# Another order for three token mixers: decay rows and logits ahead, three projections behind the normed keys, attention rows of the output product early

### What is the reference?

```python
def second_block(x, ...):
    for l in range(DEPTH_2):                       # 2 layers
        h = rmsnorm(x, g_mix_pre[l])
        (a_q, a_k, a_v, a_z, a_b, a_a, b_q, b_k, b_v, b_qi, b_ki, b_wi,
         c_q, c_f, c_i, c_g) = jnp.split(h @ w_in[l], SPLIT_POINTS, axis=-1)
        o_a = gated_deltanet(a_q, a_k, a_v, a_z, a_b, a_a, ...)   # width 512
        o_b = dsa_attention(b_q, b_k, b_v, b_qi, b_ki, b_wi)      # width 256
        o_c = hgrn2(c_q, c_f, c_i, c_g, ...)                      # width 256
        mix = jnp.concatenate([o_a, o_b, o_c], axis=-1) @ w_out[l]
        x = x + rmsnorm(mix, g_mix_post[l])
        ...                                                       # feed-forward part

def gated_deltanet(q, k, v, z, b, a, conv_w, a_log, dt_bias, norm_g):
    qkv = jax.nn.silu(causal_depthwise_conv(jnp.concatenate([q, k, v], -1), conv_w))
    ...
    q = l2norm(to_chunks(q, ...)) * (DN_DHEAD ** -0.5)
    k = l2norm(to_chunks(k, ...))
    G = jnp.cumsum(gate_chunks(g), axis=-1)
    decay = jnp.exp(jnp.where(causal, G[..., :, None] - G[..., None, :], -jnp.inf))
    M = jnp.where(strict, beta[..., :, None] * (k k^T) * decay, 0.0)
    T = triangular_solve(eye + M, eye, ...)
    ...

def dsa_attention(q, k, v, qi, ki, wi):            # the 64 best keys of each query
    ...
    p = jax.nn.softmax(logits, axis=-1)            # logits = q k^T * SA_DHEAD ** -0.5
    ...
```

### What was edited?

The change alters the order of the work, and no operation of it. On TensorE the decay rows (G, Gb, bb) come after the first key tile, before the second; the last key tile and the first value tile follow, then the square sums and the logits, then the second value tile. The products of normed keys and the transposes kt come next; cf, Z of level 0, cq, ci and the transposes vt follow in this order. VectorE and ScalarE follow: the decay arguments stand between the convolutions of queries and keys, the logits of the first half stand ahead of the norming, the softmax sums stand ahead of the levels. At the end, the six banks from oam to the first two output tiles are taken at once, and the products of `cat` rows 4 and 5 for the first token half run while TensorE used to wait for squares.

```diff
@@ TensorE
-                for name in ("aq", "ak", "av"):
-                    by_feature(slab3(name), name, 0, 4, h)
...
-                pe.wait_ge(S("qkv_steps"), due("qkv_steps", 1))
-                for g in range(4):
-                    tiles(ph3, ("l2", g), ...)
-                w = slab3("cqf")
-                by_feature(w, "cq", 0, 2, h)
-                by_feature(w, "cf", 256, 2, h)
+                def pair_of(w, key, c0, K=KT):
+                    tiles(ph3, key, [(half(i), lambda k, f=i: w[:, k, c0 + f * P:c0 + (f + 1) * P], h) for i in range(2)], K)
+                by_feature(slab3("aq"), "aq", 0, 4, h)
...
+                pair_of(w_ak, ("ak", 0), 0)
                 pe.wait_ge(S("g_ready"), due("g_ready", 1))
                 b = ph3.bank(pe, "G")
...
+                pair_of(w_ak, ("ak", 1), 256)
...
+                pair_of(w_av, ("av", 0), 0)
+
+                pe.wait_ge(S("qkv_steps"), due("qkv_steps", 1))
+                for g in range(4):
+                    tiles(ph3, ("l2", g), ...)
                 ph3.freed(pe, ("bq", 0))
                 for t in range(TT):
                     pairs_by_rows("lg", qb, kbb, t)
+                pair_of(w_av, ("av", 1), 256)
...
                 pe.wait_ge(S("qk_normed"), due("qk_normed", 2))
...
                 for t in range(TT):
                     turn(("kt", t), [kn[:, h_, at(t)] for h_ in range(DNH)])
-                for t in range(TT):
-                    turn(("vt", t), [vn[:, h_, at(t)] for h_ in range(DNH)])
-
+                w = slab3("cqf")
+                pair_of(w, ("cf", 0), 256)
                 for g in range(2):
                     pe.wait_ge(S("B_ready"), due("B_ready", g + 1))
                     turn(("Z", 0, g), [BT[0][:, 2 * g + i, t, :] for i in range(2) for t in range(TT)])
+                pair_of(w, ("cq", 0), 0)
...
                 tiles(ph3, "ci", ...)
+                pe.wait_ge(S("qkv_steps"), due("qkv_steps", 2))
+                for t in range(TT):
+                    turn(("vt", t), [vn[:, h_, at(t)] for h_ in range(DNH)])
...
+                b_oam = [ph3.bank(pe, ("oam", g)) for g in range(2)]
+                b_oc, b_ocm = ph3.bank(pe, "oc"), ph3.bank(pe, "ocm")
+                b_out = [ph3.bank(pe, ("out", 0, j)) for j in range(2)]
+
+                def attended(j, tiles_):
+                    w = slab3("out", j)
+                    for i in tiles_:
+                        for k in (4, 5):
+                            mm(PS[:, b_out[j], th(i)], w[:, k, th(i)], cat[:, k, th(0)], start=(i == 0 and k == 4), stop=False,
+                               skip_group_check=True)
+
+                ph3.freed(pe, "ob")
+                attended(0, range(4))
                 pe.wait_ge(S("oa_squares"), due("oa_squares", 1))
...
+                attended(1, range(2))
                 pe.wait_ge(S("oc_squares"), due("oc_squares", 1))
...
+                attended(1, range(2, 4))
                 pe.wait_ge(S("oa_ready"), due("oa_ready", 1))
@@ VectorE
-                conv_tiles(0, "aq")
-                conv_tiles(1, "ak")
-                dve.sem_inc(S("conv_ready"), 1)
-                conv_tiles(2, "av")
-                dve.sem_inc(S("conv_ready"), 1)
...
+                for g in range(2):
+                    conv_tile(0, "aq", g)
                 b = ph3.read(dve, "G")
...
                     ins.then_inc(S("DT_arg"), 1)
+                for g in range(2):
+                    conv_tile(1, "ak", g)
+                dve.sem_inc(S("conv_ready"), 1)
...
+                conv_tile(2, "av", 0)
...
+                logits(0)
+                dve.wait_ge(S("l2_ready"), due("l2_ready", 1))
...
+                logits(1)
                 for g in range(2):
                     b = ph3.read(dve, ("kk", g))
                     V.tensor_tensor(z4(MT, g), PS[:, b, :], z4(MT, g), ALU.mult).then_inc(psum_free[b], 1)
...
+                conv_tile(2, "av", 1)
+                dve.sem_inc(S("conv_ready"), 1)
...
+                for t in range(TT):
+                    soften(t)
...
```

More of the change, by code:

```diff
@@ L64 @@
     "decay_exps": 4,
-    "qkv_steps": 3,
+    "qkv_steps": 2, "l2_ready": 1,
     "dt_steps": 3,
@@ L996, in _ @@
                     pairs_by_rows("is", qi, kii, t)
-                for name in ("aq", "ak", "av"):
-                    by_feature(slab3(name), name, 0, 4, h)
-                    last_unit3[where3[(name, 0)]] = (name, 1)
-                pe.wait_ge(S("qkv_steps"), due("qkv_steps", 1))
-                for g in range(4):
-                    tiles(ph3, ("l2", g), [(half(i), lambda k: C("ones"), lambda k, f=2 * g + i: sc3[:, f, :])
-                                           for i in range(2)], 1)
-                w = slab3("cqf")
-                by_feature(w, "cq", 0, 2, h)
-                by_feature(w, "cf", 256, 2, h)
-                last_unit3[where3[("cqf", 0)]] = ("cf", 0)
+                def pair_of(w, key, c0, K=KT):
+                    tiles(ph3, key, [(half(i), lambda k, f=i: w[:, k, c0 + f * P:c0 + (f + 1) * P], h) for i in range(2)], K)
+                by_feature(slab3("aq"), "aq", 0, 4, h)
+                last_unit3[where3[("aq", 0)]] = ("aq", 1)
+                w_ak, w_av = slab3("ak"), None
+                pair_of(w_ak, ("ak", 0), 0)
                 pe.wait_ge(S("g_ready"), due("g_ready", 1))
@@ L1021, in _ @@
                                                for i in range(2) for t in range(TT)], 1)
+                pair_of(w_ak, ("ak", 1), 256)
+                last_unit3[where3[("ak", 0)]] = ("ak", 1)
+                w_av = slab3("av")
+                pair_of(w_av, ("av", 0), 0)
+                pe.wait_ge(S("qkv_steps"), due("qkv_steps", 1))
+                for g in range(4):
+                    tiles(ph3, ("l2", g), [(half(i), lambda k: C("ones"), lambda k, f=2 * g + i: sc3[:, f, :])
+                                           for i in range(2)], 1)
                 ph3.freed(pe, ("bq", 0))
@@ L1025, in _ @@
                     pairs_by_rows("lg", qb, kbb, t)
+                pair_of(w_av, ("av", 1), 256)
+                last_unit3[where3[("av", 0)]] = ("av", 1)
                 pe.wait_ge(S("qk_normed"), due("qk_normed", 2))
                 qn, kn, vn = cs[:, 0:4, :], cs[:, 4:8, :], cs[:, 8:12, :]
-                at = lambda t: slice(t * P, (t + 1) * P)
                 quads = lambda f: [(slice((2 * i + t) * P, (2 * i + t + 1) * P), *f(i, t)) for i in range(2) for t in range(TT)]
@@ L1041, in _ @@
                     turn(("Z", 0, g), [BT[0][:, 2 * g + i, t, :] for i in range(2) for t in range(TT)])
+                pair_of(w, ("cq", 0), 0)
+                last_unit3[where3[("cqf", 0)]] = ("cq", 0)
                 w = slab3("cig")
                 tiles(ph3, "ci", [(slice(t * HG, (t + 1) * HG), *by_tok(w, 0, HG, t)) for t in range(TT)], KT)
+                pe.wait_ge(S("qkv_steps"), due("qkv_steps", 2))
+                for t in range(TT):
+                    turn(("vt", t), [vn[:, h_, at(t)] for h_ in range(DNH)])
                 for lv in range(1, 6):
@@ L1157, in _ @@
                     last.then_inc(psum_full, 1)
+                b_oam = [ph3.bank(pe, ("oam", g)) for g in range(2)]
[9 more added lines that the diff above has]
+                attended(0, range(4))
                 pe.wait_ge(S("oa_squares"), due("oa_squares", 1))
                 for g in range(2):
-                    tiles(ph3, ("oam", g), [(half(i), lambda k: C("ones"), lambda k, f=2 * g + i: sc3[:, f, :])
-                                            for i in range(2)], 1)
+                    for i in range(2):
+                        last = mm(PS[:, b_oam[g], half(i)], C("ones"), sc3[:, 2 * g + i, :], start=True, stop=True)
+                    last.then_inc(psum_full, 1)
                 pe.wait_ge(S("Sh_ready"), due("Sh_ready", 1))
                 pe.wait_ge(S("qdec2_ready"), due("qdec2_ready", 1))
-                b = ph3.bank(pe, "oc")
+                b = b_oc
                 for i in range(2):
@@ L1177, in _ @@
                 last.then_inc(psum_full, 1)
+                attended(1, range(2))
                 pe.wait_ge(S("oc_squares"), due("oc_squares", 1))
-                tiles(ph3, "ocm", [(half(i), lambda k: C("blk"), lambda k, i=i: sc3[:, 6 + i, :]) for i in range(2)], 1)
-                ph3.freed(pe, "ob")
+                for i in range(2):
+                    last = mm(PS[:, b_ocm, half(i)], C("blk"), sc3[:, 6 + i, :], start=True, stop=True)
+                last.then_inc(psum_full, 1)
+                attended(1, range(2, 4))
                 pe.wait_ge(S("oa_ready"), due("oa_ready", 1))
@@ L1193, in out_unit @@
                     w = slab3("out", j)
-                    b = ph3.bank(pe, ("out", t, j))
+                    b = ph3.bank(pe, ("out", t, j)) if t else b_out[j]
                     for i in range(4):
@@ L1197, in out_unit @@
                             between()
-                        for k in range(KT):
```

(73 more changed lines are left out.)

### What did one profiled run look like?

One profiled execution on the slowest core, in us unless ns is written; L12 is line 12 of the kernel. 1 busy time (PEld: TensorE's weight loads), 2 busy tenths in 40 slices (PEclk: granted clock), 3 DMA queues, 4 the chain that ended last, 5 costly groups with the idle time before them and its releaser, 6 DMA issues.

```text
span 1855.8 us, 22876 instructions
## 1 busy us (share of the span) xinstructions
PE 1760.0 (95%) x9896; PEld 1333.0 (72%) x9896; DVE 620.3 (33%) x1266; ACT 283.5 (15%) x436; POOL 65.1 (4%) x74
## 2 busy tenths in 40 slices
PE   6999899979999999999798989999999898999997
PEld 2437798864554545444687979988898797998887
DVE  2007513121111101011276634444047664454403
ACT  2003302020000000000124321000011432200001
POOL 4000000000000000000001200000000121000000
PEclk8999999979999999999999999999999999999999
DMA  9763213727999999998352022544334202245340
GB/s 347 281 241 134 94 51 131 268 98 292 429 428 426 429 428 426 428 428 355 109 182 91 1 91 91 178 140 147 148 110 171 102 1 91 92 142 175 138 151 31
DMA packets 116703, 375.64 MB, mean 202 GB/s; under 512 B 12714, under 2 KB 62226, under 8 KB 101136
## 3 DMA queue, kind: packets, MB, share of 16 engines
q1 hardware_dynamic: 115236, 373.54, 52.5%
q0 software_dynamic: 1216, 0.89, 0.2%
q10 hardware_dynamic: 172, 0.05, 0.0%
HBM read 373.41 MB, written 1.05 MB: 202 GB/s over the span
## 4 chain that ended last, share of the span: by engine, by line
PE 47%; DVE 3%; ACT 1%; issue 0%; DVEq 0%
PE PS L549 28%; PE PS L1257 6%; PE PS L1224 3%; PE PS L1199 3%; PE PS L1266 2%; PE PS L950 1%; PE PS L959 1%; DVE arena L2423 0%; PE PS L913 0%; PE PS L942 0%; DVE ring L2268 0%; PE PS L929 0%; PE PS L1076 0%; DVE ring L2262 0%; PE PS L1155 0%
## 5 line engine op out<-in xcount | busy, mean ns | idle before, releaser
L549 PE MATMUL PS<-arena,ring 128*128 128x256 f32 (+1 forms) x2624 | 587.7, 386 | 2.7 <-DMA ring<-in_w_in_dram 1.7
L549 PEld LDWEIGHTS PS<-arena,ring 128*128 128x128 f32 x2624 | 498.3, 190 | 88.0 <-issue 17.4
L836 PE MATMUL PS<-ring,arena 128*64 128x512 f32 x1024 | 225.3, 593 | 7.9 <-DMA ring<-in_moe_w_dram 6.8
L836 PEld LDWEIGHTS PS<-ring,arena 128*64 128x64 f32 x1024 | 74.2, 137 | 155.8 <-issue 155.8
L867 PE MATMUL PS<-ring,arena 128*64 128x512 f32 x512 | 113.4, 595 | 0.5 <-ACT arena L1556 0.5
L1257 PE MATMUL PS<-arena,ring 128*128 128x256 f32 x512 | 110.8, 379 | 0.0
L2163 DVE SCALAR_TENSOR_TENSOR arena<-PS,colsL,arena 128x255 f32<-128x255 f32 (+2 forms) x248 | 108.1, 477 | 4.4
L1257 PEld LDWEIGHTS PS<-arena,ring 128*128 128x128 f32 x512 | 97.3, 190 | 13.2
L2161 DVE TENSOR_SCALAR arena<-PS,colsL 128x256 f32<-128x256 f32 x112 | 49.0, 479 | 158.8 <-PE PS L549 144.6
L549 PE MATMUL PS<-arena 128*128 128x128 f32 (+3 forms) x704 | 87.6, 282 | 6.8 <-DVE arena L2361 3.3
L549 PEld LDWEIGHTS PS<-arena 128*128 128x128 f32 (+2 forms) x704 | 82.8, 188 | 12.4 <-issue 5.3
(11 more groups left out here) (367 smaller groups left out, 1517.0 us busy)
## 6 DMA issues: line engine op xcount, KB each, us to landing
ring<-in_moe_w_dram SPq DMA_DIRECT2D x96, 2048.0 KB, 16.5
ring<-in_w_in_dram SPq DMA_DIRECT2D x23, 2048.0 KB, 8.4
ring<-in_ffn_w_up_dram SPq DMA_DIRECT2D x44, 1024.0 KB, 7.1
ring<-in_w_mod_dram SPq DMA_DIRECT2D x24, 1024.0 KB, 9.8
ring<-in_ffn_w_down_dram SPq DMA_DIRECT2D x10, 2048.0 KB, 7.9
ring<-in_w_out_dram SPq DMA_DIRECT2D x4, 2048.0 KB, 7.8
ring<-in_w_gla_br_dram SPq DMA_DIRECT2D x2, 2048.0 KB, 7.6
ring<-in_w_o_dram SPq DMA_DIRECT2D x2, 2048.0 KB, 8.7
```

The costliest lines, as they stand in the source:

```text
L549: last = mm(PS[:, b, place] if not isinstance(place, tuple) else PS[place[0], b, place[1]], lhsT(k), rhs(k), start=(k == 0), stop=(k == K ...
L836: last = mm(PS[e * SLOTS:(e + 1) * SLOTS, 4 + j, :], hg[:, k, e * SLOTS:(e + 1) * SLOTS], expert_slab(2 * j + e, KT)[:, k, :], start=(k == ...
```

### What were the times without the change?

| | |
|---|---|
| median of 3 runs | 1859.28 us |
| the profiled execution, its time and its span | 1857.63 us, 1855.8 us |
| granted TensorE clock, mean share of full speed | 0.978 |
| TensorE busy | 1760.0 us (95% of the span) |
| VectorE busy | 620.3 us (33%) |
| ScalarE busy | 283.5 us (15%) |
| mixers of the first layer, from the first keys to the first up projection | 910 to 1142 us of the span |
| decay rows G, then Gb and bb on TensorE (start of G to start of the logits) | 996.63 to 1001.19 us |
| wait of TensorE for the last squares of o_c | 1.35 us at 1109.78 us |
| 32 matmul instructions of the output product (L1199) | 3.74 us at 1138.53 us |
| VectorE frees the last bank of hS | 1097.32 + 1.21 us |

### Did it help?

The kernel now needs 1.0% less time.

The changed kernel takes 1840.58 us, median of 4 runs (1837.79 to 1841.44), against 1859.53 us for the kernel before on the same chip. The ratio is 0.9898, with a 95% interval of 0.9881 to 0.9915. The profiled execution of the changed kernel, 1837.79 us, is the fastest of the four; the others took 1840.51 to 1841.44 us. So the 19.8 us that the two traces differ by is 0.8 us more than the difference of the medians.

The account below looks back on a forecast made before the run. TensorE was taken to bound the mixers, so its idle time counts: two layers of 4.4 us (first stretch) plus 3.0 us (second) make 14.8 us, and 1859.3 - 14.8 = 1844.5; predicted 1845 us, range 1841 to 1852.

Parts of the forecast that it names:

- The waits of the first stretch: TensorE around projections, logits and transposes: 6.7 us of waits go, 2.3 us come back, net 4.4 us a layer.
- 1.8 us of waiting hidden inside the group of 16 transposes: 16 transposes span 3.67 us, 16 others take 1.91; about 1.8 us was read as waiting that the new order removes.
- a new wait of 2.3 us for the key squares: Decay arguments and a copy precede the key convolution: squares end at 979.5 us, TensorE arrives at 977.2, giving back 2.3 us.
- the forecast 8.8: Worth of the new front order in the two layers, 8.8 us, forecast at 4.4 us a layer.
- The waits of the second stretch: Before the output product: early attention rows fill waits of 1.8 and 1.35 us, shorten 1.6 by about 0.4; net 3.0 a layer.
- the worth of the early rows: Attention-row products of the output, moved into the waits for squares: 3.0 us a layer.
- the forecast 14.8: Whole gain over two layers, 2 x (4.4 + 3.0) = 14.8 us, expected to reach the kernel's end.
- its fast end: Lower limit of the predicted range for the whole kernel, 1841 us.
- The strongest way to the other side: VectorE delivers mask products and last value convolution late: 5 us more a layer at two places, about 1864 us; slower 0.03.

### Why was the prediction right in direction and short in size?

**What made the kernel 19 us faster.** Most of it, 15.8 of the 19.8 us between the two traces, is TensorE's waiting for VectorE and ScalarE that the new order fills with work. The other 4.0 us is TensorE's clock: it fell behind some of these waits and slowed the work that followed, which it does less often now. The split takes the same stretches from executions in which they ran at full clock behind their waits. From the first query projection (`aq`) to level 1 the old order then took 86.06 us (in the kernel before with extra products in its wait for the logits) and the new one 81.30, so 4.76 us of waiting a layer; from the `oa` products to the up projection it was 44.92 (first layer of that same kernel) and 41.79, so 3.13 us. Twice their sum is 15.8 us. The kernel before took 1.66 and 3.03 us more than 44.92 in the second stretch and 0.29 and 0.71 more than 86.06 in the first; the changed kernel takes 1.69 us more than 81.30 in one layer. That is 5.69 - 1.69 = 4.0 us. The split holds for the two executions that were traced. The changed one was the fastest of its four (1837.79 us at a mean granted clock of 0.984; the others took 1840.51 to 1841.44 us at 0.983), so in the others the clock may have given less; that was not traced.

**The waits of the first stretch: sized right, with one of them misread.** The prediction put them at 4.4 us a layer net: transposes that waited 1.80 and 2.92 us for late-read logits no longer wait, 1.8 us of waiting hidden inside the group of 16 transposes and 0.2 us behind it go, and a new wait of 2.3 us for the key squares comes. They were 4.76 us; the new wait is 2.43 us and the others are gone. But the 16 transposes did not wait for 1.8 us: over the 3 us from 1014 us TensorE was busy for 2.80 us at a granted clock of 0.50. The worth given to this part came out right for another reason. With extra products that kept the clock up in the kernel before, the same 16 took 2.13 us and not 3.67, but 1.74 us of waiting for VectorE came right behind them, and the next projection started no earlier. VectorE's pace set that start, and the slow clock only covered the wait. With the new order of projections, decay rows and logits alone, and the output product as before, the kernel took 1850.28 us against 1859.03. That the traces give this stretch 8.83 us in the two layers for the forecast 8.8 is partly luck: 9.5 us of waits and 1.0 us of slow clock went, and 1.7 us of new slow clock came.

**The waits of the second stretch: right, 3.1 us a layer for 3.0.** The prediction laid the attention rows of the output product, moved ahead, into three waits. They fill the first, of 1.8 us, and 0.3 and 1.2 us remain of the others, 1.35 and 1.6.

**The step that failed: the second stretch was priced by its waits alone.** The prediction set the worth of the early rows at 3.0 us a layer; the trace shows 4.79 and 6.16 us, so 10.95 us in the two layers for 6.0, which is the whole of what the forecast lacks. Behind the 1.8 us wait the granted clock had fallen to 0.50 (1.2 GHz; over the 4 us from 1571 us, in the second layer, its mean was 0.50), and the square sums and the products of `oc` behind them ran at or near half speed (2.55 + 2.66 + 2.88 us in the second layer, 1.99 + 1.45 + 1.58 after). The trace of the kernel before held this in plain sight: 8 instructions of square sums in 3.01 us at one place, while 16 of the same shape took 3.62 us elsewhere. The test that isolates it: with the early products added to the kernel before as extra work, their results thrown away, the kernel took 1854.68 us, a ratio of 0.9982 (0.9973 to 0.9992) to the time before, and the stretch took 4.7 us less in the two layers though it had more to do. By cause and over both stretches, the 5.0 us between the forecast 14.8 and the 19.8 of the traces are 4.0 us of clock, net of what the next paragraph tells, and 1.0 us of waits sized a little low. With nothing in the range for the clock, its fast end lay too near.

**The clock also took something back.** Behind the new 2.43 us wait it fell in one of the two layers, which cost 1.69 us there (square sums 5.41 us against 3.72). The prediction did not have this either. The Trainium skill, "TensorE: Matmul & The Clock Gate", section "What's actually happening", says that a gate passes all or half of the clock pulses according to how busy the engine has lately been, and that the point of change varies from run to run. The traces agree: 1.00 and 0.50 are the levels seen, and the same wait was followed by either.

**The strongest way to the other side did not come.** The prediction named as its strongest rival that VectorE, with more work ahead of the key products, makes the first level of the triangular inverse and the PSUM banks late, 5 us a layer at each of two places. TensorE shows no wait between the square sums and the first level, and from there to the first `oa` product it takes 71.35 us as before.

### What carries over to other kernels?

Price a wait of TensorE with what runs behind it: compare the duration of the next groups with the same groups elsewhere and read the granted clock there; where it is at half, filling the wait is worth more than the wait. But slow work costs nothing if another engine sets when the next step can start, so look for the next wait before adding it up. If nothing useful can be moved into such a wait, even throw-away products that fit it can pay: 4.7 us in the trace here, 1.5 to 5.0 us by the interval of the whole time, and nothing that can be told at another place, where VectorE set the next start.

### What did the runs show of the hardware that had not been expected?

- A wait of only 1.77 us was followed by the half clock in five of the six times it was looked at: in both layers of the kernel before, in both layers of the kernel with the new front and the old output product, and in the second layer of the kernel before with extra products in its wait for the logits. In the first layer of that last kernel the square sums took 1.99 us at full clock behind the same wait.
- Behind the 2.4 us wait for the key squares the clock fell in two of four cases: in one of the two layers of the changed kernel, and in one of the kernel with the new front and the old output product. The cost, 1.69 and 1.67 us, was nearly the same.
- What decides whether it falls is not settled by these runs. A clock that falls in some executions and not in others would fit the spread of one kernel: the kernel before had spans of 1852.9 us at a mean granted clock of 0.981 and 1859.4 us at 0.976. These two executions have no trace.
